# Splitting an expert item's results into a high and a low rounded part, and adding them to x by one-pass products

## The chip, the cores and the metric

The kernel runs on one core of one Trainium2 chip. The metric is the device time of one execution in microseconds; several runs are made, and their median counts. TensorE computes the matrix products, VectorE (DVE) and ScalarE (ACT) the elementwise work, GpSimd (POOL) a few selections and indirect transfers; SyncE (SP) issues the transfers of the weights.

## The reference, cut to what matters

Two decoder layers over 256 tokens of 1024 features: the first with sliding-window attention and a dense SwiGLU, the second with stick-breaking attention and a mixture of eight experts, of which every token takes two. The change is in the mixture:

```python
logits = (t @ router).astype(jnp.float32)
top_vals, top_idx = lax.top_k(logits, TOP_K)
gates = jax.nn.softmax(top_vals, axis=-1)
combine = jnp.sum(jax.nn.one_hot(top_idx, N_EXPERTS, dtype=jnp.float32) * gates[..., None], axis=1)
out = jnp.zeros_like(t)
for e in range(N_EXPERTS):
    out = out + combine[:, e:e + 1].astype(t.dtype) * swiglu(t, w_gate[e], w_up[e], w_down[e])
```

Everything is float32. An expert's three matrices are 1024 x 3584, 1024 x 3584 and 3584 x 1024.

## The kernel before, in words

Until about 400 us the kernel computes the first layer, the second attention and the routing. From then on it works through *items*. An item is one expert with up to 96 of its tokens (three chunks of 32, a *heavy* item) or 64 (two chunks, a *light* one). The experts are sorted by their number of tokens, and items 1 and 7 are the light ones. Items 0 to 6 are written out; item 7 and any repeated pass stand in a loop whose bounds are read from memory, so that the waits in it are against register values (`item`, lines 1217, 1724 and 2441, and the loops at 1233, 1810 and 2478).

SyncE brings an item's weights in 24 loads of 1.8 MB: eight of gate rows, eight of up rows, eight of down rows (`expert_loads`, line 860). Ten slots hold them. A load is issued when TensorE has used up the slot's contents, and the next item's loads follow those of the present item without a break.

TensorE's item (line 2441): products of the gathered tokens with the gate weights; a small product that sums up the slots of the next item (`slot_sums`), for which it waits for VectorE's `place_ready` and `weights_ready`; the up products; then the down products (`expert_down`, line 2412) over four groups j, each with two loads. After j = 1 it adds the results of the *previous* item to x: `results_back` (line 2396). For each token block tb, chunk c and quarter q it multiplies a one-hot matrix `place_back` (32 slots by 128 tokens) with the results `y_sb` (32 slots by 256 columns). The four quarters lie in the four groups of 32 rows of the array. They go to PSUM banks 0 to 3, from which VectorE adds them to x (`results_added`, line 1717). After the last item `last_scattered` (line 2453) does the same with all eight banks; it waits first for `place_back_ready` and then for each bank that it needs.

ScalarE's item (line 1217): SiLU of each gate bank; at the item's end it copies the results from PSUM banks 6 and 7 (keys `("y", 0)` and `("y", 1)`) to `y_sb` and frees the banks.

VectorE's item (line 1724): `rows_placed` makes the one-hot matrices of the previous item; it chooses the slots of the next one (`choose`, `choose_weights`), copies the slot sums, multiplies SiLU with the up products and the token's weight, transposes the outcome for the down products, transposes the rows that GpSimd gathered for the next item, and adds the results of the previous item (`results_added`). Behind the loop stands `rows_placed` once more, for the last item (line 1815), and then the final norm.

All order between engines is by semaphores that are counted: `psum_full` and `psum_free` of each bank (`full`, `freed`, `begin`, `taken`, lines 659 to 682), `place_back_ready`, `gathered_ready` and others. `qT` is a tile of the second attention; its space is used again for `y_sb` (columns 0 to 2) and for the gathered rows `h_rows` (columns 4 to 6). `late_area` and `split_area` are two views of the same memory, one in float32 and one in the rounded type. A product of two operands of the rounded type takes one pass; of two float32 operands it is done at full precision. The earlier layers use such splits throughout (`product`, line 1868).

Of the kernel before, what the change touches and what calls it, by code (L numbers as in the profile page):

```python
# [6 lines left out]
F32 = mybir.dt.float32  # L7
F32R = mybir.dt.float32r
I32 = mybir.dt.int32
U32 = mybir.dt.uint32  # L10
ALU = mybir.AluOpType
# [4 lines left out]
P = 128  # L16
# [387 lines left out]
def build(nc, a):  # L404

    ctx = ExitStack()
    with ctx:
        def sb(name, shape, dt=F32):
            return ctx.enter_context(nc.sbuf_tensor(name, shape, dt))

        def sem(name):
            return ctx.enter_context(nc.semaphore(name))
# [8 lines left out]
        work = free_later[:, TB * D + 4096:TB * D + 4096 + 4608]  # L421

        qT = sb("qT", [P, FT, SEQ])
        consts = sb("consts", [P, C_COLS])
# [137 lines left out]
        w0 += DT * CAP  # L562
        place_back = late_area[:, w0:w0 + CHUNKS * SEQ].rearrange("p (c s) -> p c s", c=CHUNKS)
        w0 = split_size + input_size
        hidden_turned = late_area[:, w0:w0 + CHUNKS * SPAN].rearrange("p (c f) -> p c f", c=CHUNKS)
        y_sb = qT[:, 0:CHUNKS, 0:OUT]
        h_rows = qT[:, FT // 2:FT // 2 + CHUNKS, :]
# [13 lines left out]
        loads_used = sem("loads_used")  # L581
        scattered = sem("scattered")
        hidden_ready = sem("hidden_ready")
        next_rows_ready = sem("next_rows_ready")
# [382 lines left out]
        def _(act):  # L967
# [249 lines left out]
            def item(i):  # L1217
                for b in range(2 * chunks(i)):
                    p = full(act, ("g", b), i)
                    freed(nc.scalar.activation(by_rows_of_down(swiglu_part(b)), from_bank(p), ACT.Silu), ("g", b))  # L1220
                p = full(act, ("y", 0), i)
                freed(nc.scalar.copy(y_sb[:, 0:2, :], p.rearrange("p (c n) -> p c n", c=2)), ("y", 0))  # L1222
                if chunks(i) == CHUNKS:
                    p = full(act, ("y", 1), i)
                    freed(nc.scalar.copy(y_sb[:, 2, :], p[:, 0:OUT]), ("y", 1))

# [22 lines left out]
        def _(dve):  # L1249
# [459 lines left out]
            def rows_placed(parts):  # L1709
# [5 lines left out]
                ins.then_inc(place_back_ready, 1)  # L1715

            def results_added(i):

                for q in range(GROUPS):
                    p = full(dve, ("back", q), i).rearrange("p (t n) -> p t n", t=TB)  # L1720
                    part = x[:, :, q * OUT:(q + 1) * OUT]
                    freed(V.tensor_tensor(part, part, p, ALU.add), ("back", q))  # L1722

            def item(i, first=False):
# [29 lines left out]
                if not first:  # L1754
                    results_added(i)

            def row_added(tb, dh):
# [96 lines left out]
        def _(pe):  # L1854
# [541 lines left out]
            def results_back(i):  # L2396
# [7 lines left out]
                for tb in range(TB):  # L2404
                    for c in range(parts):
                        for q in range(GROUPS):
                            ins = mm(outs[q][:, tb * OUT:(tb + 1) * OUT], place_back[quad(q), c, tokens(tb)],
                                     y_sb[quad(q), c, :], (tb, c) == (0, 0), c == parts - 1, skip_group_check=True)
                            if (tb, c) == (TB - 1, parts - 1):
                                filled(ins, ("back", q))  # L2410

# [41 lines left out]
            def last_scattered(i):  # L2453
# [7 lines left out]
                for tb in range(TB):  # L2461
                    for c in range(LIGHT_CHUNKS):
                        for q in range(GROUPS):
                            ins = mm(bank[:, tb * GROUPS + q, 0:OUT], place_back[quad(q), c, tokens(tb)],
                                     y_sb[quad(q), c, :], c == 0, c == LIGHT_CHUNKS - 1, skip_group_check=True)
                    ins.then_inc(scattered, 1)
# [35 lines left out]
```

## Time and profile before

| | us |
|---|---|
| median of 3 runs | 1241.25 |
| lowest and highest | 1240.72 and 1241.27 |
| the profiled execution, its own time | 1240.56 |
| its span, first to last instruction | 1238.4 |

The profile is of one execution. Its page gives the busy time of each engine, the span in 40 slices (31 us each), the transfers, the chain of waits that ended last, and the costliest groups of instructions. The trace behind it was asked for single stretches, lines and loads. All times in it count from the first instruction. An engine's busy time is a sum over stages with different limits, so it is read together with the chain of waits and with the transfers. A product at full precision leaves two records in the trace, one of the rounded type leaves one. The records of some products are missing, and a time from issue to landing is that of the whole transfer.

### The profile page before, as it was taken

The numbers are of one execution on the slowest core, as the hardware profiler recorded it, in microseconds if no ns is written. First come the engines' busy times: TensorE is split into PE (matmuls) and PEld (weight loads), VectorE is DVE, ScalarE is ACT, GpSimd is POOL, SyncE is SP. The second block draws the span as 40 slices with busy tenths as digits, with TensorE's granted clock in tenths as the row PEclk, the third lists the DMA queues.
The fourth block names the chain that finished last, engine by engine and source line by source line (L and its number), as shares of the span: only waits on it lengthen the run. The fifth ranks groups of instructions, "written<-read, shape, count | busy, mean of one in ns | idle before, by whom it ended". The sixth has DMA issues, their size and how long they took to land.

```text
span 1238.4 us, 29207 instructions
## 1 busy us (share of the span) xinstructions
PE 1213.7 (98%) x13484; PEld 724.5 (59%) x13484; DVE 408.0 (33%) x742; ACT 240.4 (19%) x353; POOL 42.5 (3%) x54
## 2 busy tenths in 40 slices
PE   9999999999998999998999999999999999999997
PEld 7888888888876446545444533643463354346344
DVE  6977776667775103012002101300210021021022
ACT  6674434363553010000010010001000100100001
POOL 3000000000110000000000000000000000000000
PEclk9999999999999999999999999999999999999999
DMA  9745654566339999999999999999999999999995
GB/s 321 242 137 191 201 188 136 183 225 205 111 117 350 375 422 424 425 422 424 427 422 424 426 425 423 424 425 422 426 424 419 419 407 405 413 402 410 421 422 214
DMA packets 76634, 424.01 MB, mean 342 GB/s; under 512 B 4806, under 2 KB 38704, under 8 KB 51936
## 3 DMA queue, kind: packets, MB, share of 16 engines
q1 hardware_dynamic: 74448, 416.66, 84.0%
q0 software_dynamic: 1648, 4.40, 0.9%
q8 instruction: 106, 1.74, 0.6%
q10 hardware_dynamic: 416, 1.09, 0.2%
q14 instruction: 16, 0.13, 0.0%
HBM read 420.01 MB, written 2.11 MB: 341 GB/s over the span
## 4 chain that ended last, share of the span: by engine, by line
PE 85%; DMA 7%; DVE 4%; issue 2%; ACT 1%; POOL 1%; SPq 0%; POOLq 0%; DVEq 0%
PE bank L1856 84%; DMA raw_area<-in_moe_w_up 3%; DMA late_area<-in_moe_w_down 3%; DVE free_later L1441 1%; ACT free_later L1093 1%; DMA free_later<-bias_dram 1%; DMA bias_dram<-free_later 0%; DMA x<-in_x 0%; DVE split_area L731 0%; PE bank L1899 0%; DVE peak L1451 0%; DVE free_later L762 0%; POOL split_area L944 0%; POOL free_later L926 0%; PE bank L2096 0%
## 5 line engine op out<-in xcount | busy, mean ns | idle before, releaser
L1856 PE MATMUL bank<-raw_area,late_area 128*32 128x448 f32 (+1 forms) x4292 | 343.4, 465 | 0.0
L1856 PE MATMUL bank<-late_area 128*32 128x448 f32 (+1 forms) x4180 | 329.5, 463 | 4.5 <-DMA late_area<-in_moe_w_down 3.3
L1856 PE MATMUL bank<-split_area 128*128 128x512 f32 (+1 forms) x1848 | 330.9, 339 | 1.1 <-DVE split_area L1340 0.8
L1856 PEld LDWEIGHTS bank<-split_area 128*128 128x128 f32 x1848 | 283.4, 189 | 42.5 <-issue 4.5
L1856 PEld LDWEIGHTS bank<-raw_area,late_area 128*32 128x32 f32 x4292 | 155.3, 110 | 171.9 <-issue 134.4
L1856 PEld LDWEIGHTS bank<-late_area 128*32 128x32 f32 x4180 | 149.6, 109 | 170.3 <-issue 129.2
L1856 PE MATMUL bank<-free_later,late_area 128*32 128x448 f32 (+1 forms) x2088 | 177.3, 468 | 2.9 <-DMA raw_area<-in_moe_w_up 2.1
L731 DVE TENSOR_TENSOR split_area<-raw_area,split_area 128x2048 fp32r<-128x2048 f32 (+1 forms) x56 | 122.8, 2198 | 47.1 <-ACT split_area L709 47.1
L1856 PEld LDWEIGHTS bank<-free_later,late_area 128*32 128x32 f32 x2088 | 77.6, 110 | 87.4 <-issue 68.0
L1735 DVE COPY next_slots<-bank 96x3 f32<-96x3 f32 x8 | 1.3, 157 | 372.0 <-PE bank L1856 372.0
L709 ACT CAST split_area<-raw_area 128x2048 fp32r<-128x2048 f32 (+1 forms) x59 | 107.7, 1833 | 72.8 <-PE bank L1856 70.0
L1222 ACT COPY qT<-bank 128x512 f32<-128x512 f32 x8 | 4.7, 587 | 547.7 <-PE bank L1856 547.7
L1746 DVE SCALAR_TENSOR_TENSOR free_later<-bank,slot_sum,free_later 128x448 f32<-128x448 f32 x44 | 30.1, 684 | 198.7 <-PE bank L1856 193.9
L1220 ACT ACTIVATE free_later<-bank 128x448 f32<-128x448 f32 x44 | 24.0, 544 | 246.5 <-PE bank L1856 246.5
L1722 DVE TENSOR_TENSOR x<-x,bank 128x512 f32<-128x512 f32 x28 | 17.4, 682 | 117.8 <-PE bank L1856 117.8
L955 POOL DMA_INDIRECT qT<-h_dram,next_row x24 | 23.1, 962 | 763.0 <-DVE next_row L1739 758.1
L1512 DVE TENSOR_REDUCE free_later<-bank 128x256 f32<-128x512 f32 x48 | 31.9, 684 | 1.3
L1748 DVE STREAM_TRANSPOSE late_area<-free_later 128x448 f32<-128x448 f32 x44 | 28.4, 646 | 1.5
L1856 PE MATMUL bank<-qT,late_area 32*128 32x256 f32 x352 | 21.3, 383 | 0.8 <-ACT qT L1222 0.8
L1856 PEld LDWEIGHTS bank<-qT,late_area 32*128 32x128 f32 x352 | 17.3, 185 | 4.9 <-issue 4.1
L1706 DVE COPY next_sum<-next_slots 32x3 f32<-32x3 f32 x108 | 17.2, 159 | 1.8
L996 ACT ACTIVATE free_later<-x 128x512 f32<-128x512 f32 x20 | 12.5, 629 | 18.8 <-DVE x L1265 15.0
(198 smaller groups left out, 432.5 us busy)
## 6 DMA issues: line engine op xcount, KB each, us to landing
raw_area<-in_moe_w_gate SPq DMA_DIRECT2D x27, 1792.0 KB, 15.4
late_area<-in_moe_w_down SPq DMA_DIRECT2D x26, 1792.0 KB, 23.7
raw_area<-in_moe_w_down SPq DMA_DIRECT2D x26, 1792.0 KB, 24.2
late_area<-in_moe_w_gate SPq DMA_DIRECT2D x25, 1792.0 KB, 18.1
late_area<-in_moe_w_up SPq DMA_DIRECT2D x25, 1792.0 KB, 20.1
raw_area<-in_moe_w_up SPq DMA_DIRECT2D x25, 1792.0 KB, 18.8
free_later<-in_moe_w_up SPq DMA_DIRECT2D x14, 1792.0 KB, 17.2
free_later<-in_moe_w_gate SPq DMA_DIRECT2D x12, 1792.0 KB, 24.1
```

The source lines that it names most:

```text
L709: nc.scalar.copy(high[n % SPLIT][:, :, 0:c], raw[r][:, :, 0:c]).then_inc(high_done, 1)
L731: nc.vector.tensor_tensor(low[n % SPLIT][:, :, 0:c], raw[n % RAW][:, :, 0:c], high[n % SPLIT][:, :, 0:c].bitcast(F32), ALU.subtract).then_ ...
L955: pool.indirect_dma_start(out=h_rows[:, c, :], out_offset=None, in_=h_dram[:, :], in_offset=bass.IndirectOffsetOnAxis(next_row[c][:, 0:1], ...
L996: nc.scalar.activation(h[:, tb, cols], x[:, tb, cols], ACT.Square, accum_out=sumsq[:, tb, dh:dh + 1]).then_inc(sumsq_ready, 1)
L1093: ins = nc.scalar.activation(s[:, n, c0:c1], s[:, n, c0:c1], ACT.Exp, bias=shift[:, m, tb, n:n + 1], accum_out=row_sum[:, m, tb, n:n + 1])
L1220: freed(nc.scalar.activation(by_rows_of_down(swiglu_part(b)), from_bank(p), ACT.Silu), ("g", b))
L1512: ins = V.tensor_reduce(out[:, s * SEQ:(s + 1) * SEQ], p.rearrange("p (a s) -> p s a", a=2), axis=AX.X, op=ALU.add)
L1706: ins = V.tensor_copy(next_sum[j * QUAD:(j + 1) * QUAD, c, :], next_slots[c * QUAD:(c + 1) * QUAD, :])
L1722: freed(V.tensor_tensor(part, part, p, ALU.add), ("back", q))
L1746: freed(V.scalar_tensor_tensor(hidden_part, from_bank(p), weight, hidden_part, ALU.mult, ALU.mult), ("u", b))
L1748: V.transpose(hidden_turned[:, b // 2, b % 2 * PART:(b % 2 + 1) * PART], swiglu_part(b)).then_inc(hidden_ready, 1)
L1856: return nc.tensor.matmul(out, lhsT, rhs, start=start, stop=stop, **kw)
```

## The change

The results of an item are kept as two tiles of the rounded type: ScalarE's copy now rounds to `y_high`, and VectorE, behind `results_added`, subtracts it from PSUM into `y_low` and frees the bank (`results_low`). A new semaphore, `results_high`, tells VectorE that the copy is done. `place_back` moves to the rounded view of the same memory. `results_back` and `last_scattered` multiply each one-hot matrix with the high and then with the low part, into the same sum.

```diff
--- before.py
+++ after.py
@@ -420,6 +420,8 @@
         kv_area = free_later[:, TB * D:TB * D + 4096]
         work = free_later[:, TB * D + 4096:TB * D + 4096 + 4608]
 
+        with nc.sbuf_tensor("results", [P, FT, SEQ], F32R) as results:
+            pass
         qT = sb("qT", [P, FT, SEQ])
         consts = sb("consts", [P, C_COLS])
         ones = sb("ones", [P, P])
@@ -560,10 +562,12 @@
         w0 = AREA_SLOTS * SLOT
         gathered = late_area[:, w0:w0 + DT * CAP].rearrange("p (t s) -> p t s", t=DT)
         w0 += DT * CAP
-        place_back = late_area[:, w0:w0 + CHUNKS * SEQ].rearrange("p (c s) -> p c s", c=CHUNKS)
+        place_back = split_area[:, w0:w0 + CHUNKS * SEQ].rearrange("p (c s) -> p c s", c=CHUNKS)
         w0 = split_size + input_size
         hidden_turned = late_area[:, w0:w0 + CHUNKS * SPAN].rearrange("p (c f) -> p c f", c=CHUNKS)
-        y_sb = qT[:, 0:CHUNKS, 0:OUT]
+        y_high = results[:, 0:CHUNKS, :]
+        w0 = AREA_SLOTS * SLOT + DT * CAP + CHUNKS * SEQ
+        y_low = [results[:, CHUNKS, :], results[:, FT - 1, :], split_area[:, w0:w0 + OUT]]
         h_rows = qT[:, FT // 2:FT // 2 + CHUNKS, :]
         quad_logits = kv_area[:, D:D + SEQ]
         slot_rows = consts[:, C_SLOT:C_SLOT + CHUNKS]
@@ -580,6 +584,7 @@
         load_full = [sem(f"load_full{n}") for n in range(SLOTS)]
         loads_used = sem("loads_used")
         scattered = sem("scattered")
+        results_high = sem("results_high")
         hidden_ready = sem("hidden_ready")
         next_rows_ready = sem("next_rows_ready")
         gathered_ready = sem("gathered_ready")
@@ -1219,10 +1224,10 @@
                     p = full(act, ("g", b), i)
                     freed(nc.scalar.activation(by_rows_of_down(swiglu_part(b)), from_bank(p), ACT.Silu), ("g", b))
                 p = full(act, ("y", 0), i)
-                freed(nc.scalar.copy(y_sb[:, 0:2, :], p.rearrange("p (c n) -> p c n", c=2)), ("y", 0))
+                nc.scalar.copy(y_high[:, 0:2, :], p.rearrange("p (c n) -> p c n", c=2)).then_inc(results_high, 1)
                 if chunks(i) == CHUNKS:
                     p = full(act, ("y", 1), i)
-                    freed(nc.scalar.copy(y_sb[:, 2, :], p[:, 0:OUT]), ("y", 1))
+                    nc.scalar.copy(y_high[:, 2, :], p[:, 0:OUT]).then_inc(results_high, 1)
 
             b = full(act, ("first gather", 0))
             freed(nc.scalar.copy(gathered[:, 0:4, :], b[:, 0:4 * CAP].rearrange("p (t s) -> p t s", t=4)), ("first gather", 0))
@@ -1714,6 +1719,18 @@
                     ins = V.tensor_scalar(place_back[:, c, :], iota, slot_token[:, c:c + 1], None, ALU.is_equal)
                 ins.then_inc(place_back_ready, 1)
 
+            def results_low(i):
+
+                dve.wait_ge(results_high, ahead_of(i, 2, 1) + 1)
+                p = full(dve, ("y", 0), i)
+                for c in range(2):
+                    ins = V.tensor_tensor(y_low[c], p[:, c * OUT:(c + 1) * OUT], y_high[:, c, :].bitcast(F32), ALU.subtract)
+                freed(ins, ("y", 0))
+                if chunks(i) == CHUNKS:
+                    dve.wait_ge(results_high, ahead_of(i, 2, 1) + 2)
+                    p = full(dve, ("y", 1), i)
+                    freed(V.tensor_tensor(y_low[2], p[:, 0:OUT], y_high[:, 2, :].bitcast(F32), ALU.subtract), ("y", 1))
+
             def results_added(i):
 
                 for q in range(GROUPS):
@@ -1753,6 +1770,7 @@
                                 h_rows[:, c, :].rearrange("p (t f) -> p t f", t=DT)).then_inc(gathered_ready, 1)
                 if not first:
                     results_added(i)
+                results_low(i)
 
             def row_added(tb, dh):
                 first = tb * GROUPS + 2 * dh
@@ -2403,11 +2421,13 @@
                 outs = [begin(pe, ("back", q), i) for q in range(GROUPS)]
                 for tb in range(TB):
                     for c in range(parts):
-                        for q in range(GROUPS):
-                            ins = mm(outs[q][:, tb * OUT:(tb + 1) * OUT], place_back[quad(q), c, tokens(tb)],
-                                     y_sb[quad(q), c, :], (tb, c) == (0, 0), c == parts - 1, skip_group_check=True)
-                            if (tb, c) == (TB - 1, parts - 1):
-                                filled(ins, ("back", q))
+                        for y in (y_high[:, c, :], y_low[c]):
+                            for q in range(GROUPS):
+                                low = y is y_low[c]
+                                ins = mm(outs[q][:, tb * OUT:(tb + 1) * OUT], place_back[quad(q), c, tokens(tb)], y[quad(q), :],
+                                         (tb, c) == (0, 0) and not low, c == parts - 1 and low, skip_group_check=True)
+                                if (tb, c) == (TB - 1, parts - 1) and low:
+                                    filled(ins, ("back", q))
 
             def expert_down(i, begun, k):
                 for j in range(GROUPS):
@@ -2460,9 +2480,11 @@
                 taken(pe, "next", i)
                 for tb in range(TB):
                     for c in range(LIGHT_CHUNKS):
-                        for q in range(GROUPS):
-                            ins = mm(bank[:, tb * GROUPS + q, 0:OUT], place_back[quad(q), c, tokens(tb)],
-                                     y_sb[quad(q), c, :], c == 0, c == LIGHT_CHUNKS - 1, skip_group_check=True)
+                        for y in (y_high[:, c, :], y_low[c]):
+                            for q in range(GROUPS):
+                                low = y is y_low[c]
+                                ins = mm(bank[:, tb * GROUPS + q, 0:OUT], place_back[quad(q), c, tokens(tb)], y[quad(q), :],
+                                         c == 0 and not low, c == LIGHT_CHUNKS - 1 and low, skip_group_check=True)
                     ins.then_inc(scattered, 1)
 
             keep_clock(("first gather", 1), 1)
```

## Rows read from the trace of the kernel before

**Rows 1.** The page: TensorE's share among the engines' busy times, and GB/s in 40 slices.
```profile
PE 1213.7 (98%) x13484; PEld 724.5 (59%) x13484; DVE 408.0 (33%) x742; ACT 240.4 (19%) x353; POOL 42.5 (3%) x54
...
GB/s 321 242 137 191 201 188 136 183 225 205 111 117 350 375 422 424 425 422 424 427 422 424 426 425 423 424 425 422 426 424 419 419 407 405 413 402 410 421 422 214
```

**Rows 2.** The chain of waits in order of time: start us, length us, what.
```profile
656.14 495.16 PE bank L1856 x6784
...
1151.78 75.59 PE bank L1856 x1016
...
1227.39 0.59 ACT qT L1222
...
1228.10 1.19 PE bank L1856 x16
```

**Rows 3.** Three single loads: issue (ns taken, start us), then us from issue to landing.
```profile
L875 SPq DMA_DIRECT2D raw_area<-in_moe_w_down x1: 332/332/332, 622.4 to 622.4; - x1
...
DMA to landing us min/median/max: 37.9/37.9/37.9
...
L871 SPq DMA_DIRECT2D raw_area<-in_moe_w_up x1: 333/333/333, 937.4 to 937.4; - x1
...
DMA to landing us min/median/max: 18.8/18.8/18.8
...
L875 SPq DMA_DIRECT2D raw_area<-in_moe_w_down x1: 332/332/332, 1194.4 to 1194.4; - x1
...
DMA to landing us min/median/max: 29.1/29.1/29.1
```

**Rows 4.** Stretches: length, busy PE, PEld, DVE, ACT, POOL, then clock, DMA share, GB/s.
```profile
660.00:760.00 100.00, 100.00 (x1376) 46.80 (x1372) 15.16 (x46) 4.23 (x8) 2.87 (x3) 1.00 1.01 424
960.00:1060.00 100.00, 100.00 (x1384) 48.01 (x1380) 15.77 (x46) 4.23 (x8) 2.87 (x3) 1.00 0.99 410
1110.00:1165.00 55.00, 54.52 (x888) 30.88 (x884) 8.77 (x24) 0.96 (x2) 0.00 (x0) 1.00 0.98 404
656.20:659.70 3.50, 3.50 (x20) 1.11 (x24) 0.29 (x1) 0.00 (x0) 0.00 (x0) 0.52 1.00 426
```

**Rows 5.** Groups by line and shape: count, busy us, mean ns of one, idle before.
```profile
L1856 PEld LDWEIGHTS bank<-split_area 128*128 128x128 f32 x1848 | 283.4, 189 | 42.5 <-issue 4.5
...
L1856 PE MATMUL bank<-qT,late_area 32*128 32x256 f32 x352 | 21.3, 383 | 0.8 <-ACT qT L1222 0.8
...
L1441 DVE TENSOR_TENSOR free_later<-bank,free_later 128x256 f32<-128x256 f32 x8 | 3.0, 413 | 0.0
...
L1047 ACT CAST split_area<-bank 128x512 fp32r<-128x512 f32 x8 | 4.7, 587 | 11.6 <-PE bank L1856 11.6
```

**Rows 6.** TensorE in order of time: start us, length us, records, idle before.
```profile
87.98 11.69 PE L1856 MATMUL bank<-split_area 128*128 128x256 f32 x88
...
656.14 1.72 PE L1856 MATMUL bank<-free_later,late_area 128*32 128x448 f32 x8 [2.07 <-DMA raw_area<-in_moe_w_up]
...
1175.85 0.25 PE L1856 MATMUL bank<-token,free_later 128*32 128x3 f32 x9
...
1212.22 2.87 PE L1856 MATMUL bank<-qT,late_area 32*128 32x256 f32 x48
...
1221.10 6.23 PE L1856 MATMUL bank<-raw_area,late_area 128*32 128x256 f32 x112
```

**Rows 7.** VectorE in order of time: the last item's placement, first and last operation.
```profile
1217.51 0.16 DVE L1711 TENSOR_SCALAR slot_token<-slot_sum 128x3 f32<-128x3 f32 x1
...
1217.90 0.62 DVE L1714 TENSOR_SCALAR late_area<-consts,slot_token 128x256 f32<-128x256 f32 x2
```

**Rows 8.** TensorE's register and wait steps at line 680, 1226.0 to 1227.5 us.
```profile
L680 PEldq ALU_OP  x5: 32/32/36, 1226.3 to 1227.1; - x5
L680 PEldq EVENT_SEMAPHORE  x4: 51/51/51, 1226.5 to 1227.0; - x4
L680 PEldq FUSED_REGOPS  x1: 51/51/51, 1226.1 to 1226.1; - x1
```

## The prediction, made before the changed kernel had run

> **What bounds the kernel now.** I read the page first. TensorE is busy for 98% of the span, and from the fifteenth slice to the last but one the transfers run at 402 to 427 GB/s [rows 1]. Two resources look full at once, so neither line alone says what a faster product is worth; the reader is to see that busy shares can't decide it.
>
> Next the chain of waits, in order of time [rows 2]. From 656.1 on it is TensorE without a break for 495 us, and after half a microsecond another 76 us, to 1227.4. By the chain alone TensorE is the bound, and every microsecond taken off its products would come off the time.
>
> So I looked at when weights land [rows 3]. There are 192 loads, 24 to an item. The 65th (first down load of item 2) is issued at 622.4 and lands 37.9 us later, at 660.3. The 132nd lands at 956.3 (937.5 + 18.8), the last at 1223.5 (1194.4 + 29.1). That is 67 loads at 4.42 us each and then 60 at 4.45 us: one even pace from the last wait of TensorE, ahead of 656.1, to the end. Between 660 and 760 the transfer share is 1.01, and later, where loads are asked for only as TensorE frees slots, still 0.99 and 0.98 [rows 4]. TensorE finishes 3.9 us after the last landing (1227.4 - 1223.5), which is just its work on that half tile pair: the transfers and TensorE arrive at the end together. **Both are bounds, and they are tied.** Speeding one leaves the other.
>
> **The products.** The one-hot products take 21.3 us in all, 352 records [rows 5]: a full-precision product leaves two. A heavy item has 24 of them, 48 records in 2.87 us [rows 6]; four row groups run side by side, so this is twelve rounds of about 0.22 us. Afterwards a heavy item has 48 one-pass products, again twelve rounds. The nearest row for a one-pass product of 256 columns is a run of 88 in 11.69 us, 0.133 us each [rows 6]. Twelve rounds then take 1.6 us, and 1.2 us is saved; if a round were half of today's, 1.45 us. After 656.1 five heavy groups lie inside items, so TensorE gains 5 x 1.2 = 6.0 us there (bounds 0 and 7.3). The two groups before 656.1 gain about 2 us, and TensorE waits for weights there anyway.
>
> These 6.0 us are covered by the transfers. In the last item two down loads feed 6.2 us of products, 3.1 us each [rows 6], while one lands every 4.4 us. TensorE, now 6 us early, starts to wait some five loads from the end (6.0 / 1.3), 1.3 us at a time and up to about 1.9 where a landing is late, and reaches the last load when that has landed. What can still be gained is the idle time of the transfers, since slots come free earlier. Its upper bound is 2.1 us: 100 us x 0.01 + 55 us x 0.02 [rows 4], and likewise 60 x 0.035 us from the two spacings. Its lower bound is nothing. I take **-0.6 us**, nearer to nothing, because the share is a mean over 16 engines and a load lands only with its last one.
>
> **The splits inside the loop.** The copy by ScalarE keeps its price: 587 ns from PSUM to 512 rounded columns [rows 5]. VectorE gets three subtractions for a heavy item, two for a light one, at 3.0 / 8 = 0.38 us each, the row of a subtraction's kind and size [rows 5]. More important is where they stand: last in the item. VectorE used to place rows and choose the next slots while TensorE was in the down products; now all this is queued behind a wait for the item's last product. TensorE asks for its outcome only with the slot sums after the next item's gate products, at 24 us even in a light item (1151.8 to 1175.9) [rows 2, 6], and for the placed rows later still, so I cost it at nothing. Should that cover be gone, one item would wait for two subtractions and one placement, some 2 us. Banks 6 and 7 come free 1 us later, and are wanted again after the gate products at the earliest. No transfer is added or moved; the gathers of GpSimd hang on a product after the gate stage, as before. One-hot rows in rounded form cost VectorE the same 0.62 us for two.
>
> **The tail** has no cover. Now: last down product at 1227.4, copy to 1227.98, one-hot products from 1228.10 [rows 2], and behind them VectorE's sums. The rows of the last item were placed at 1217.5, long before [rows 7]. Afterwards, counted from 1227.98:
> - to VectorE with its two register waits 0.17 us (bounds 0.1 and 0.3; ScalarE to TensorE takes 0.12 now);
> - two subtractions, 0.67 us (bounds 0.6 and 0.75) until the next can start, for the placement overlaps the end of the second;
> - the placement, now behind them: from 1217.51 to 1218.52, 1.0 us [rows 7];
> - TensorE's waits: `last_scattered` waits first for the placed rows and then twelve times for banks. Now ten of these register steps run from 1226.1 to 1227.1 beside the last products [rows 8]. The first will now hold the others back, so that 1.0 us, 0.04 us of hand-over and 0.14 us for the last two come onto the path: 1.2 us (bounds 0.6 and 1.3).
>
> That is 3.0 us, so the first one-hot product starts at 1231.0 in place of 1228.1: +2.9 us. Half the products lie ahead of VectorE's first sum, four rounds; at full clock they save 4 x 0.1 = 0.4 us. But TensorE now idles for 3.6 us ahead of them. After an idle stretch of 2.07 us ahead of 656.14 [rows 6] the granted clock stood at 0.52 (the 1.2 GHz level) for 3.5 us [rows 4]; at that level a one-pass round takes as long as a full-precision round now and nothing is saved. I take -0.2, between the two. The rest of the tail is VectorE's chain, which only moves. **Tail: +2.7 us** (bounds 1.8 and 3.2: the low ends with 0.4 saved, the high ones with nothing).
>
> **Sum.** -0.6 + 2.7 = +2.1 us. The profiled execution took 1240.56 us, 0.69 us under the median 1241.25; it becomes 1242.7, and the median 1243.3. The bounds give 1241.25 - 2.1 + 1.8 = 1241.0 and 1241.25 + 3.2 = 1244.5.
>
> **Rivals.**
> 1. *TensorE was the bound.* For it: the chain, and 410 and 404 GB/s where earlier 424 moved [rows 4], which by bytes is 3.3 + 2.6 us lost. Then earlier slots give back the 6.0 us, and the time is 1241.25 - 6.0 + 2.7 = 1238.0, faster. Against it: the even spacing of landings. Chance 0.07.
> 2. *One-pass weights aren't hidden.* Each round would be a weight load and then a product; a weight load of 128 columns lasts 0.19 us [rows 5]. At 0.19 + 0.11 = 0.30 us a round, a group takes 3.6 us, 0.7 more than now; five make TensorE late by 3.5 us, and the time is 1241.25 + 3.5 + 2.9 = 1247.7, slower. It decides from a round of 0.22 us upwards. Against it: the run of 88 at 0.133 us, each with a load of its own over all 128 rows [rows 6]. Chance 0.05. The Trainium skill, "TensorE: Matmul & The Clock Gate", section "The mechanism", says that a weight load overlaps products in flight only where their row groups differ; here consecutive rounds use the same four. With that page's load time (columns / 1.2, 107 ns for 128) a round would come to about today's 0.22 us, the groups would save nothing, and by that the sum would be +2.9 us, an estimate. The row of 88 speaks against the rule: those loads and products share all row groups.
> 3. *The clock falls in the last waits for weights.* TensorE will idle again and again in the last item. A wait as long as the 2.07 us at 656 would cost 3.5 us x 0.48 = 1.7 us [rows 4, 6] if it came just ahead of the last load: 1245.0, slower. The longest that I reckon with is 1.9 us, a little short of it. Chance 0.09.
> 4. *It doesn't do what it says*: rounded products cost two passes still. Nothing saved, no transfer gained: +2.9 us, 1244.2. Chance 0.03.
>
> The forecast has the remaining 0.76.
>
> **Chances.** A measurement of this kernel can tell some 0.2% from no change, 2.5 us. The forecast's +2.1 lies close under that: I give a quarter of it (0.20) to more than 2.5 us, the rest, 0.56, to no change. Slower: 0.20 + 0.05 + 0.09 + 0.03 = 0.37. Faster: 0.07. The range 1241.0 to 1245.2 takes in the bounds and rival 3, and leaves out 1 and 2.
>
> **What would show it.** Right: one-hot groups of heavy items near 1.6 us; waits for down weights in the last item that weren't there; last landing within 2 us of 1223.5; the first one-hot product of the end 3.6 us after the last copy's start, with VectorE's two subtractions, the placement and then TensorE's register waits before it. Wrong: TensorE unbroken to the end with the last landing some 6 us earlier (rival 1); groups of 2.8 us or longer (2 and 4); a clock row at 0.5 before 1227 (3); TensorE waiting between gate and up products, which would mean that the late VectorE work isn't covered.

## The result, and the profile after

The changed kernel takes **1243.39 us** (median of 18 runs, 1242.24 to 1244.75) beside 1241.04 us of the kernel before on the same chip (18 runs, 1240.18 to 1241.65): a ratio of 1.0019, 95% interval 1.0013 to 1.0025, that is +2.35 us. The forecast was +2.1 us. The interval stays clear of 1: the kernel is slower, by a little less than the 2.5 us from which the prediction would have called it so. The profiled execution took 1243.59 us (span 1241.5) where that of before took 1240.56 (span 1238.4).

First the page: the line of the engines and the transfers in 40 slices.

```profile
PE 1206.0 (97%) x13484; PEld 718.0 (58%) x13484; DVE 416.8 (34%) x764; ACT 240.4 (19%) x353; POOL 42.5 (3%) x54
...
GB/s 322 239 136 196 200 185 133 189 218 204 111 122 355 372 421 424 426 422 424 426 422 425 424 425 423 424 425 422 425 424 426 424 419 420 413 405 414 423 424 131
```

Beside [rows 1] TensorE has 7.7 us less work and the span is 3.1 us longer. That is what a tie looks like from one side: what TensorE saved was not on the path, and what was added was.

The longest pieces of the chain of waits from 656 us on, in order of time (start us, length us, what), show where TensorE's time went.

```profile
656.54 488.02 PE bank L1874 x6755
1145.10 42.47 PE bank L1874 x453
1187.72 35.98 DMA raw_area<-in_moe_w_down
1223.75 3.71 PE bank L1874 x64
1229.87 1.21 issue
1231.09 1.25 PE bank L1874 x14
1233.08 1.34 ACT free_later L1001 x4
```

In [rows 2] TensorE ran without a break to 1227.4. Now the chain passes over to a transfer: the last load is issued at 1187.7, 6.7 us earlier than in [rows 3], and takes 36.0 us where it took 29.1. It lands at 1223.7, 0.2 us later than before. The earlier issue only made the load stand longer in the queue.

The waits of TensorE between 660 and 1232 us, by what ended them (us in total, times, longest):

```profile
PE bank L1874 <- issue: 4.2, 2, 3.7
PE bank L1874 <- DMA late_area<-in_moe_w_down: 2.7, 3, 1.5
PE bank L1874 <- DMA raw_area<-in_moe_w_down: 2.1, 2, 1.5
PE bank L1874 <- DMA raw_area<-in_moe_w_up: 1.1, 1, 1.1
PE bank L1874 <- DMA free_later<-in_moe_w_down: 0.6, 1, 0.6
```

Seven waits for weights, 6.5 us together, stand where the same view of the kernel before has none (a further profile of it has one, below). Nothing waits for VectorE or ScalarE: the splits inside the items stay covered. Of the 4.2 us under "issue", 3.7 us are the stand ahead of the last one-hot products.

TensorE in order of time in the last item (start us, length us, records, idle before):

```profile
1206.64 3.66 PE L1874 MATMUL bank<-late_area 128*32 128x256 f32 x64 [1.50 <-DMA late_area<-in_moe_w_down]
1210.23 0.86 PE L1874 MATMUL bank<-results,split_area 32*128 32x256 f32 x20
1210.93 0.29 PE L1874 MATMUL bank<-split_area 32*128 32x256 f32 x4
1211.04 0.77 PE L1874 MATMUL bank<-results,split_area 32*128 32x256 f32 x20
1211.64 0.29 PE L1874 MATMUL bank<-split_area 32*128 32x256 f32 x4
1211.86 2.80 PE L1874 MATMUL bank<-late_area 128*32 128x256 f32 x48
...
1219.48 2.80 PE L1874 MATMUL bank<-raw_area,late_area 128*32 128x256 f32 x48 [0.61 <-DMA raw_area<-in_moe_w_down]
1223.75 3.66 PE L1874 MATMUL bank<-raw_area,late_area 128*32 128x256 f32 x64 [1.47 <-DMA raw_area<-in_moe_w_down]
1231.09 2.08 PE L1874 MATMUL bank<-results,split_area 32*128 32x256 f32 x32 [3.68 <-issue]
```

The heavy group of 48 products starts at 1210.23 and the next products at 1211.86, 1.63 us later. [rows 6] give the old group its whole length, 2.87 us; from start to next start it took 2.81 (1212.22 to 1215.03):

```profile
1215.03 3.00 PE L1856 MATMUL bank<-late_area 128*32 128x256 f32 x50
```

The transfers set the pace of the down products to the very end, and behind them stand 3.68 us in which TensorE does nothing. What happens there is in VectorE's order and in TensorE's register steps (line 685; count, durations in ns, first and last start):

```profile
1228.18 0.76 DVE L1727 TENSOR_TENSOR results<-bank,results 128x256 fp32r<-128x256 f32 x2 [13.75 <-ACT results L1227]
1228.85 0.16 DVE L1716 TENSOR_SCALAR slot_token<-slot_sum 128x3 f32<-128x3 f32 x1
...
1229.24 0.62 DVE L1719 TENSOR_SCALAR split_area<-consts,slot_token 128x256 fp32r<-128x256 f32 x2
1232.36 1.29 DVE L1778 TENSOR_TENSOR x<-x,bank 128x512 f32<-128x512 f32 x2 [2.50 <-PE bank L1874]
```

```profile
L685 PEldq ALU_OP  x6: 32/32/36, 1230.0 to 1231.0; - x6
L685 PEldq EVENT_SEMAPHORE  x4: 51/51/51, 1230.2 to 1230.8; - x4
L685 PEldq FUSED_REGOPS  x1: 51/51/51, 1229.9 to 1229.9; - x1
```

ScalarE's copy ends at 1228.06. Then come the subtractions (1228.18), the placement (1228.85 to 1229.86), which [rows 7] have at 1217.5, and only then TensorE's eleven register steps (1229.9 to 1231.0), which [rows 8] have beside the last down products. VectorE's first sum starts at 1232.36; before it started at 1229.31.

Last the stretches: length, busy PE, PEld, DVE, ACT, POOL, then clock, transfer share, GB/s.

```profile
960.00:1060.00 100.00, 100.00 (x1396) 47.44 (x1388) 16.95 (x49) 1.50 (x3) 2.88 (x3) 1.00 1.01 420
1110.00:1165.00 55.00, 54.46 (x868) 29.12 (x864) 5.88 (x19) 0.96 (x2) 0.00 (x0) 1.00 1.00 419
1189.00:1224.00 35.00, 29.66 (x502) 16.04 (x498) 8.78 (x15) 0.00 (x0) 0.00 (x0) 1.00 0.82 345
1228.00:1229.60 1.60, 0.00 (x0) 0.00 (x0) 1.35 (x6) 1.34 (x2) 0.00 (x0) 1.00 0.00 0
1231.00:1232.40 1.40, 1.31 (x24) 1.32 (x28) 0.04 (x1) 0.00 (x0) 0.00 (x0) 0.50 0.00 0
```

The transfer share has come back to 1.01 and 1.00 where [rows 4] have 0.99 and 0.98, and 410 and 404 GB/s have become 420 and 419. Yet the last load lands no earlier. The same view of the last loads shows how that can be, first before and then after the change:

```profile
1215.00:1219.00 4.00, 4.00 (x80) 2.43 (x80) 3.34 (x8) 0.00 (x0) 0.00 (x0) 1.00 1.01 430
1215.00:1219.00 4.00, 3.66 (x64) 1.98 (x64) 0.00 (x0) 0.00 (x0) 0.00 (x0) 1.00 0.50 211
```

After the change the share there is 0.50: half of the transfer engines' time stands idle, while the last two loads still land 4.27 us apart (TensorE's waits for them end at 1219.48 and 1223.75). Part of the bytes came earlier; the part that each load has to wait for did not. The clock, full until 1229.6, is at half when the last one-hot products run.

### The profile page after: what moved, and what is told of

The parts are those of the page before. It is cut to its first block, busy times and chain, and to the rows that moved or that the text cites. A ratio compares the mean times of both kernels' runs of the same rounds, so it can differ in the third digit from the quotient of the medians.

```text
span 1241.5 us, 29244 instructions
## 1 busy us (share of the span) xinstructions
PE 1206.0 (97%) x13484; PEld 718.0 (58%) x13484; DVE 416.8 (34%) x764; ACT 240.4 (19%) x353; POOL 42.5 (3%) x54
## 4 chain that ended last, share of the span: by engine, by line
PE 82%; DMA 10%; DVE 4%; issue 2%; ACT 1%; POOL 1%; SPq 0%; DVEq 0%; POOLq 0%
PE bank L1874 81%; DMA raw_area<-in_moe_w_up 3%; DMA raw_area<-in_moe_w_down 3%; DMA late_area<-in_moe_w_down 3%; DVE free_later L1446 1%; ACT free_later L1098 1%; DMA free_later<-bias_dram 0%; DMA bias_dram<-free_later 0%; DMA x<-in_x 0%; DVE split_area L736 0%; PE bank L1917 0%; DVE peak L1456 0%; DVE free_later L767 0%; POOL split_area L949 0%; POOL free_later L931 0%
## 5 line engine op out<-in xcount | busy, mean ns | idle before, releaser
L1874 PE MATMUL bank<-split_area 128*128 128x256 f32 (+2 forms) x1896 | 334.4, 337 | 1.1 <-DVE split_area L1345 0.8
L1874 PEld LDWEIGHTS bank<-split_area 128*128 128x128 f32 (+1 forms) x1896 | 285.8, 189 | 42.6 <-issue 4.5
L1227 ACT CAST results<-bank 128x512 fp32r<-128x512 f32 x8 | 4.7, 586 | 548.0 <-PE bank L1874 548.0
L1727 DVE TENSOR_TENSOR results<-bank,results 128x256 fp32r<-128x256 f32 x16 | 6.0, 420 | 138.1 <-ACT results L1227 138.1
L1874 PE MATMUL bank<-results,split_area 32*128 32x256 f32 x304 | 12.8, 302 | 3.7 <-issue 3.7
```

The costliest lines, as they stand in the source:

```text
L1874: return nc.tensor.matmul(out, lhsT, rhs, start=start, stop=stop, **kw)
```

## The experiments

The theory, **A**: transfers and TensorE are tied, TensorE's gain turns into waits for weights, and the whole cost lies behind the last down product. The rivals: **B**, TensorE is the bound, so its saving should count; **C**, the transfers alone set the end, and TensorE has slack; **D**, the subtractions inside the items cost something. The runs fall into three sets, each timed against the kernel before in the same set (1240.89 us for the first, 1240.99 for the second; the last set has one run of each).

**The products alone.** The first run keeps the one-pass products of the high part and has no low part: no subtraction, and ScalarE frees the banks as before.

```diff
-                results_low(i)
...
-                        for y in (y_high[:, c, :], y_low[c]):
-                            for q in range(GROUPS):
+                        for q in range(GROUPS):
...
```

> One-pass products alone: ScalarE rounds the results and frees their banks as before, there is no low part, and each one-hot product is done once, in one pass. It leaves the low part of every item out of the result. Theory A (TensorE and the transfers are tied, so time saved on products inside the items is covered by the landings; the change's cost is all behind the last down product): a heavy group falls from 2.87 to about 0.85 us, nothing of it shows, and the end gains some 0.6 us, as two rounds of 0.12 us take the place of four of 0.22 ahead of VectorE's first sum: 1240.4 us (1239.8 to 1241.0). Theory B (TensorE is the bound): five groups at 2.0 us less each, 1231 us.

Measured 1239.97 us (median; lowest and highest 1238.28 and 1240.88), ratio to the kernel before 0.9988 (95% interval 0.9978 to 0.9997). TensorE has even less to do than after the change, and the time falls by 0.9 us, not by ten. TensorE's last two groups:

```profile
1223.62 3.66 PE L1873 MATMUL bank<-raw_area,late_area 128*32 128x256 f32 x64 [1.65 <-DMA raw_area<-in_moe_w_down]
1228.06 0.75 PE L1873 MATMUL bank<-results,split_area 32*128 32x256 f32 x16 [0.78 <-ACT results L1227]
```

The last load is as late as before (1223.6), and the tail is [rows 2] with shorter products: the first sum starts at 1228.62 and not at 1229.31. B is out.

**TensorE made slower.** The kernel before with each one-hot product inside the items done twice.

```diff
-                    for c in range(parts):
+                    for c, again in [(c, again) for c in range(parts) for again in range(2)]:
...
```

> The kernel before with every one-hot product of results_back done twice into the same sum, so that an item's results are added twice (items 0 to 6; the last stays). Twelve more rounds of 0.216 us for a heavy group, 2.6 us; five heavy groups lie behind the last wait for weights at 656 us. Theory A (a tie, no slack on TensorE's side): all of it shows, +13 us, 1254 us (1252 to 1255). Theory C (the transfers alone set the end and TensorE has slack to spare): under +6 us. If the two groups ahead of 656 us showed too, it would be +17 us.

Measured 1254.27 us (4 runs, 1253.99 to 1256.67), ratio 1.0109 (1.0094 to 1.0125), +13.4 us. In its trace each of the five heavy groups takes 5.46 us where it took 2.87, and the light group at 685 us, which lies behind 656 us too, 3.74 where it took 2.01: 14.7 us in all, so nearly all of it shows. The missing 1.3 us is about what TensorE has to spare when the clock stays at full behind 656 us, as it did in this run's profile (a further profile of the kernel before shows that below). C is out, and with the first run the tie stands from both sides: less work gains nothing, more work costs nearly its full length.

**Both parts twice.** The changed kernel with high and low products inside the items done twice, which brings a heavy group to 3.07 us from start to next start, 0.26 us more than before the change.

```diff
-                        for y in (y_high[:, c, :], y_low[c]):
+                        for n, y in enumerate((y_high[:, c, :], y_low[c], y_high[:, c, :], y_low[c])):
...
```

> The changed kernel with high and low products of results_back done twice into the same sum (items 0 to 6 are added twice). A heavy group rises from 1.63 to some 2.95 us, about what it took before the change; five of them give 6.6 us. Theory A: TensorE idles for weights some 6.5 us in the last item of the changed kernel, so this fits in: 0 to +1 us over the changed kernel, 1243.4 to 1244.4 us, and the waits of the last item shrink to under 1 us in all. Theory B (TensorE is the bound): +6.6 us, 1250 us.

Measured 1245.19 us (1242.59 to 1247.01), ratio 1.0031 (1.0022 to 1.0040). That is +4.3 us where the changed kernel has +2.35, and above the range stated for A. Of 8.2 us of TensorE time that came back (5 x 1.44, and 0.95 in the light group) 6.2 us were absorbed, and no wait for weights is left behind 660 us, as A has it. What A's range left out is TensorE's excess over the kernel before, 5 x 0.26 + 0.17 = 1.5 us. The remaining 0.5 us isn't separated: with TensorE as the bound, what happens at 656 us comes through to the end, and in this run's profile TensorE's wait there ends 2.0 us later than in that of before (658.10 us). This run also holds a reading that matters below:

```profile
1230.90:1234.40 3.50, 0.00 (x0) 0.00 (x0) 1.61 (x6) 1.87 (x2) 0.00 (x0) 1.00 0.00 0
1234.40:1235.30 0.90, 0.85 (x28) 0.86 (x32) 0.06 (x1) 0.00 (x0) 0.00 (x0) 1.00 0.00 0
```

Here TensorE stands for 3.58 us, about as long as after the change, and the clock stays at full.

**The splits inside the items alone.** Items 0 to 6 are split; the last item's low part is left out.

```diff
+                if not isinstance(i, int):
+                    freed(nc.scalar.copy(y_high[:, 0:2, :], p.rearrange("p (c n) -> p c n", c=2)), ("y", 0))
+                    return
...
-                results_low(i)
+                if isinstance(i, int):
+                    results_low(i)
...
```

> The split stays in items 0 to 6; the last item's low part is left out: ScalarE frees its bank, VectorE subtracts nothing, and the last one-hot products are done with the rounded results alone. Theory A (the cost lies behind the last down product alone): the end is that of the kernel before with shorter products, 1240.5 us (1239.9 to 1241.1), the one-hot rows are placed around 1217 us and TensorE's register waits run beside its products again. Theory D (the subtractions inside the items cost: VectorE's later placement and choice, banks freed later, the order of transfers): it stays near 1243 us.

Measured 1240.0 us (1238.82 to 1242.79), ratio 0.9993 (0.9984 to 1.0002). All the subtractions of seven items, with all that queues behind them on VectorE, cost nothing that can be seen: the run without any subtraction, which has the same tail (1.34 us, table below), took 1239.97. D is out; the cost sits in the last item.

**Placement first.** Now the parts of the tail. VectorE's placement goes ahead of the subtractions, where it no longer waits for the last results.

```diff
-                if not first:
-                    rows_placed(range(chunks(i - 1) if isinstance(i, int) else CHUNKS))
...
+                rows_placed(range(chunks(i) if isinstance(i, int) else CHUNKS))
                 results_low(i)
...
-            rows_placed(range(LIGHT_CHUNKS))
```

> The changed kernel with VectorE's placement (slot_token and the two one-hot matrices of place_back) moved from behind the subtractions to ahead of them, at the end of the same item; nothing else. If the whole cost is the chain behind the last down product, the first one-hot product follows the subtractions: their end at 1228.94 plus 0.15 for the handover, 1229.1, with TensorE's register waits out of the way while it stands there. With the clock still at full, because the stand is 1.7 us and not 3.7, the first half group takes 0.8 us and the sum begins at 1229.9 against 1229.31 in the kernel before: +0.6, so 1241.5 us beside 1240.9 of the kernel before (range 1241.2 to 1242.0, the upper end with the clock at half). If the cost lies inside the items (the subtractions there, or the copy), it stays near 1243.3.

Measured 1241.12 us (1240.58 to 1241.79), ratio 1.0000 (0.9991 to 1.0009): +0.13 us over the kernel before, and not +2.35. TensorE's last group waits for the subtractions alone:

```profile
1229.09 1.22 PE L1872 MATMUL bank<-results,split_area 32*128 32x256 f32 x32 [1.66 <-DVE results L1727]
```

It starts at 1229.09 as expected, and the sum at 1229.88, 0.79 us later. Moving one call took out the placement, the register steps behind it and the fallen clock.

**The wait moved.** Placement where the change put it, but TensorE's wait for it behind the waits for the banks.

```diff
-                pe.wait_ge(place_back_ready, i + 1)
                 for b in range(2 * CHUNKS):
                     taken(pe, ("u", b), i if b < 2 * LIGHT_CHUNKS else E - 2)
                 for q in range(GROUPS):
                     taken(pe, ("back", q), i)
+                pe.wait_ge(place_back_ready, i + 1)
```

> The changed kernel with one wait of TensorE moved: in the last scatter the wait for place_back stands behind the waits for the u and back banks, ahead of the two that end it. If the eleven register steps that run from 1229.90 to 1231.03 are a cost of their own, most of them are now done before VectorE is, and the first product starts at about 1230.1 and not 1231.09: 0.8 to 1.0 us less than the changed kernel, 1242.4 us (range 1242.0 to 1242.8). The clock has fallen by then (at 1229.65 in the changed kernel), so the first half group stays at 1.25 us. If the steps only fill a time in which something else was late, there is no change: 1243.3.

Measured 1242.33 us (1241.44 to 1242.95), ratio 1.0010 (1.0001 to 1.0019), +1.34 us over the kernel before, 1.0 less than the changed kernel. The register steps now start at 1226.0, beside the last down products, and the last group follows the placement:

```profile
1230.01 1.22 PE L1874 MATMUL bank<-results,split_area 32*128 32x256 f32 x32 [2.78 <-DVE split_area L1719]
```

The register steps are thus a cost of their own, 0.90 us: TensorE stands for 2.78 us where it stood for 3.68. (The first one-hot product itself starts 1.08 us earlier, but the last down product ended 0.18 us earlier too.) One thing came out other than expected: the stand is 2.78 us long and the granted clock stays at 1.00 through the products, so the first half group takes 0.80 us and not 1.25. So the tail is 1.37 us shorter than that of the changed kernel: 0.90 us by the register steps, the rest by the clock.

**Products to hold the clock.** The same with three products into bank 0 ahead of the wait; they are overwritten.

```diff
+                for _ in range(3):
+                    mm(bank[:, 0, :], ones[:, :], ones[:, :].unsqueeze(1).to_broadcast([P, 4, P]), True, True)
                 pe.wait_ge(place_back_ready, i + 1)
```

> The same as the run with the wait moved, with three products of 512 columns at full precision put into bank 0 ahead of the wait for place_back, whose result is overwritten; they add TensorE work in its idle stretch and change nothing that is computed. If the first half group took 1.25 us because the granted clock was 0.5 there, it now takes about 0.8 us with the clock at 1.0, and the time is 0.4 us below the run with the wait moved: about 1242.0 (range 1241.6 to 1242.4). If the products were slow for another reason (the turn between high and low parts), the group stays at 1.25 us and the time at that run's.

Measured 1241.73 us (1241.07 to 1242.71), ratio 1.0006 (0.9997 to 1.0015). The time lies where it was expected, but not for the reason given: the run before had kept its clock already, and the first half group takes 0.80 us in both. From the end of the last down product to the first sum the two differ by 0.08 us (3.58 and 3.50), and the intervals of the two ratios overlap. The run says nothing on the clock.

**High parts ahead.** Placement first, and in the last scatter the high products of the first token block ahead of the wait for the low parts.

```diff
...
-                taken(pe, ("y", 0), i)
...
+                pe.wait_ge(results_high, ahead_of(i, 2, 1) + 1)
...
+                    order = [(part, c) for part in range(2) for c in range(LIGHT_CHUNKS)]
+                    for part, c in order:
+                        if (tb, part, c) == (0, 1, 0):
+                            taken(pe, ("y", 0), i)
...
```

> The changed kernel with the placement ahead of the subtractions, and in the last scatter the products of the high parts of the first token block ahead of the wait for the low parts. If the whole cost is behind the last down product, only the low parts' half of the first half group is left on the chain: high products from 1228.2 to 1228.6, low parts ready at 1228.94, their products 0.15 us later for 0.4 us, so the sum starts at 1229.5 against 1229.31 in the kernel before: +0.2, 1241.1 us beside 1240.9 (range 1240.7 to 1241.5). If the subtractions or the copy cost anything inside the items, 1242 or more.

Measured 1240.73 us (1239.79 to 1242.15), ratio 0.9997 (0.9988 to 1.0006). Only the low half of the first group is left behind the subtractions:

```profile
1228.39 0.51 PE L1872 MATMUL bank<-results,split_area 32*128 32x256 f32 x8 [0.70 <-ACT results L1227]
1229.27 0.98 PE L1872 MATMUL bank<-results,split_area 32*128 32x256 f32 x24 [0.37 <-DVE results L1727]
```

The change can be had at the time of the kernel before. No version with both parts came out measurably below it, as a tie would have it.

**The landings of the kernel before, three times more.** One term of the sum, what the transfers gain, can't be read from one pair of profiles.

> The kernel before, unchanged, for the one term of the sum that a single profile can't settle: from the landing of the 65th expert load to that of the last took 563.18 us in the profile of before and 563.01 in that of the changed kernel. If the idle transfer time of the kernel before delays its landings by 0.6 us, as the sum had it, this stretch is 563.6 us in the mean of these three profiles; if landings are set by transfer engines that never idle, it is 563.0 to 563.2, as in the profiles of the changed kernel and its variants.

> The same kernel a second time: 563.6 us in the mean if idle transfer time delays landings by 0.6 us, 563.0 to 563.2 if it does not; and the end of the last down product at 1227.3 to 1228.2 us, as in the variants so far.

> The same kernel a third time, with the same two readings: 563.6 us against 563.0 to 563.2 from the 65th landing to the last, the last down product done between 1227.3 and 1228.2 us.

From the 65th landing to the last, the three profiles have 563.54, 563.14 and 563.19 us, 563.3 in the mean; the first profile of before has 563.18. The changed kernel and its variants with less TensorE work have 562.96 to 563.16, and 562.26 in the run with the placement first. The last down product ended at 1227.58, 1227.45 and 1226.75 us, the last earlier than stated. The mean lies nearer to 563.2 than to 563.6: a gain of 0.2 to 0.3 us, at most half of what the sum had.

The second of these profiles holds a reading on the tie itself:

```profile
1223.79 3.66 PE L1856 MATMUL bank<-raw_area,late_area 128*32 128x256 f32 x64 [1.22 <-DMA raw_area<-in_moe_w_down]
```

Here the clock stays at full behind the wait at 656 us, where the first profile has 0.52 for 3.5 us [rows 4]. TensorE comes to the light item's one-hot group 27.28 us after that wait and not 28.96, is thus 1.7 us early, and at the end waits 1.22 us for the last load. The last down product ends at the old time (1227.45 us; 1227.33 in the first profile). So the unchanged kernel, too, gains nothing when TensorE gets time back.

All runs side by side: the tail is the time from the end of the last down product to VectorE's first sum, from one profile of each; the last two columns are differences from the kernel before, of the tail and of the medians.

| run | last landing | last down product ends | first one-hot product | first sum | tail | tail less 1.98 | median less before |
|---|---|---|---|---|---|---|---|
| before | 1223.47 | 1227.33 | 1228.10 | 1229.31 | 1.98 | | |
| changed | 1223.70 | 1227.41 | 1231.09 | 1232.36 | 4.95 | +2.97 | +2.35 |
| high part only | 1223.57 | 1227.28 | 1228.06 | 1228.62 | 1.34 | -0.64 | -0.92 |
| last item high only | 1224.44 | 1228.14 | 1228.93 | 1229.48 | 1.34 | -0.64 | -0.89 |
| placement first | 1223.73 | 1227.43 | 1229.09 | 1229.88 | 2.45 | +0.47 | +0.13 |
| wait moved | 1223.53 | 1227.23 | 1230.01 | 1230.81 | 3.58 | +1.60 | +1.34 |
| wait moved, products | 1223.24 | 1226.95 | 1229.65 | 1230.45 | 3.50 | +1.52 | +0.74 |
| high parts ahead | 1223.98 | 1227.68 | 1228.39 | 1229.83 | 2.15 | +0.17 | -0.26 |

The medians follow the tails in all seven, each 0.25 to 0.8 us below them, 0.4 us in the mean. That part doesn't lie behind the tail: from the first sum to the end of the span all eight profiles have 9.1 to 9.2 us. It lies ahead of the tail, or in the choice of the profiled execution of before, whose own time is 0.3 to 0.5 us under the medians of before. The tail itself is steady: the three further profiles of before have 1.98 to 1.99 us.

## Why the prediction was right

**The tie** was right, and it was the step that decided. By the chain [rows 2] alone the change would have been a gain of 6.0 - 2.7 = 3.3 us. The even spacing of landings [rows 3] said that nothing ahead of the last landing could be gained beyond the transfers' idle time. The runs with fewer and with more products show both halves of it.

**The products** were right: 1.63 us for a heavy group beside the 1.6 worked out from the run of 88, a saving of 1.18 us where 1.2 was reckoned with, and 6.5 us of new waits for weights in the place of what was saved. One count was off: behind 656.1 us there also stands the group of light item 1 (at 685.1 us, 2.01 us, now 1.23), which the prediction put ahead of it. So 6.7 us were saved and not 6.0; the transfers cover that as well. In the last item the waits are 0.55 to 1.5 us long where 1.3 to 1.9 was reckoned with, and the clock stands at 1.00 behind them, so that rival 3 did not come to pass here.

**One-pass weights** (rival 2) are hidden. The groups of one-hot products by line and shape (count, busy us, mean ns of one):

```profile
L1874 PE MATMUL bank<-results,split_area 32*128 32x256 f32 x304 | 12.8, 302 | 3.7 <-issue 3.7
L1874 PEld LDWEIGHTS bank<-results,split_area 32*128 32x128 f32 x304 | 10.8, 198 | 7.0 <-issue 7.0
```

A round of the heavy group takes 1.63 / 12 = 0.136 us, less than one of its weight loads alone (0.198 us). The Trainium skill, "TensorE: Matmul & The Clock Gate", section "The mechanism", lets a weight load overlap only products in flight in other row groups; consecutive rounds here use the same four, and by that rule a round would be a load and a product in turn. The measurement is against it for these products. The same section of the Trainium skill also has a load pulled ahead where it targets a background weight buffer; the prediction left that out, and the measurement doesn't contradict it.

**The splits inside the items** cost nothing, as said: no wait for VectorE after 660 us, and the run without the last item's low part is no slower than the kernel before.

**The transfers' idle time** (-0.6 us) is the first term that was mis-sized. The pair of profiles has +0.2 at the last landing, the landings' own stretch -0.2 to -0.3, the medians about -0.4, part of which may be the choice of profile. The last two lie inside the bounds (-2.1 to 0), near their upper end. The reason given for staying near nothing held: the share rose by 0.02, or about 1 us in a stretch of 55, and the last landing did not follow. That a load lands with its last engine, whatever the mean of the 16 does, is borne out by the end of the trace: at a share of 0.50 the last two loads still land 4.27 us apart. Which engines run ahead, and why, is not shown.

**The tail** (+2.7 us) came out by its parts, counted as the prediction did from the copy's end: hand-over 0.12 us (0.17), subtractions 0.67 until the next operation starts (0.67), placement 1.01 (1.0), TensorE's waits 1.23 (1.2). The first one-hot product is 3.03 us behind the copy, where 3.0 was forecast. The runs that take the placement out and move the wait away show the parts as causes, not only as rows that stand in sequence: moving the wait took 0.90 us off the stand.

**The shorter products** (-0.2 us) are the second mis-sized term. The profile after has +0.06 there: 1.25 us for the first half group and not 1.19, at half clock. But at full clock, in the run with both parts twice, the half group takes 0.79 us after the same stand, which is the full -0.4. Taking the middle was reasonable for want of a row that decides, but that it fits the median is luck: the row it rests on, a wait of 2.07 us with the clock at half behind it, doesn't repeat (last section), and which value an execution gets was not settled. At full clock the tail is +2.39 us (in that run 1230.87 to 1235.24, 4.37 us, against 1.98), at half +2.97; less the 0.4 us ahead of the tail the two give +2.0 and +2.6, on either side of the +2.35 measured.

## What to carry to other kernels

Before pricing a faster engine, lay the landings of its inputs beside its chain: if both arrive at the end together, only work behind the last arrival counts, and there even register steps of 0.1 us have a price. When an operation is put last on an engine's queue, look at what used to stand there: here the placement and TensorE's register steps lost their cover together, and the order of two calls made up 2.2 of the 2.35 us.

## What the runs showed of the hardware that was not expected

The granted clock does not follow from the length of a stand alone. In the changed kernel it fell to 0.5 at 1229.65, 2.2 us after the last down product, in a stand of 3.68 us. In the run with both parts twice it stayed at 1.00 through a stand of 3.58 us and the products behind it, and in the run with the wait moved through one of 2.78 us. The waits of 1.5 us for weights left it at 1.00 every time, and a wait of 3.86 us in the run with the high part alone was followed by 0.50 (1187.1 to 1190.5 us).

The wait at 656 us, on which the prediction's clock terms rest, shows the same. It is 2.07 us long in the profile of before, with 0.52 behind it [rows 4], and 2.07 us in that of the changed kernel, with the clock at full:

```profile
656.54 0.96 PE L1874 MATMUL bank<-free_later,late_area 128*32 128x448 f32 x8 [2.07 <-DMA raw_area<-in_moe_w_up]
```

```profile
656.20:659.70 3.50, 3.16 (x36) 1.43 (x40) 1.33 (x2) 0.00 (x0) 0.00 (x0) 1.00 1.03 438
```

Of the four profiles of the unchanged kernel three have the clock at half behind this wait and one at full.

Transfer share and landing time came apart: 410 and 404 GB/s became 420 and 419, with a last landing that moved by 0.2 us the other way; and at 0.50 and 211 GB/s the last two loads landed 4.27 us apart, where it had been 4.24 at 1.01 and 430.
